# Second column half of a slot's result in the free part of the gathered rows, and weights in quarters of a group at the start of three stages

## The chip, the cores and the metric

The kernel runs on one core of a Trainium2 chip, in float32. The metric is the device time of one execution in microseconds (us). TensorE multiplies matrices, VectorE, ScalarE and GpSimd do elementwise work, and SyncE mostly issues DMAs. In rows of the profile they are PE (PEld for its weight loads), DVE, ACT, POOL and SP; a name with a q behind it is the engine's instruction queue.

## The reference, cut to what matters

One decoder block on 2048 tokens of width 1024. One projection feeds a gated mixer ("gating") and rotary attention; both go through an output projection ("mixing"), and then a mixture of 32 experts, of which each token takes 4.

```python
xn = _rmsnorm(h, norm1_g[layer])
proj = jnp.einsum('bsd,de->bse', xn, w_in[layer])
a_u, a_v, q, k, v = jnp.split(proj, cuts, axis=-1)
...
mixed = jnp.concatenate([a_out, b_out], axis=-1).astype(h.dtype)
h = h + jnp.einsum('bse,ed->bsd', mixed, w_out[layer])
hn = _rmsnorm(h, norm2_g[layer])
h = h + _moe(hn, ...)
return _rmsnorm(h, normf_g)

def _moe(xn, w_router, b_router, w_gate_up, b_gate_up, w_down, b_down):
    ...
    xs = xf[tok]                                   # rows sorted by expert
    hgu = lax.ragged_dot(xs, w_gate_up, group_sizes) + b_gate_up[e_sorted]
    gate = jnp.minimum(hgu[:, :D_FF], SWIGLU_LIMIT)
    up = jnp.clip(hgu[:, D_FF:], -SWIGLU_LIMIT, SWIGLU_LIMIT)
    act = (up + 1) * (gate * jax.nn.sigmoid(gate * SWIGLU_ALPHA))
    y = lax.ragged_dot(act, w_down, group_sizes) + b_down[e_sorted]
    y = y * gate_sorted[:, None].astype(y.dtype)
    out = jnp.zeros((t, d), y.dtype).at[tok].add(y)
```

## The kernel before

Seven stages follow one another with a barrier between them: gating (0 to 362 us of the span), rotary (to 612), attention (to 998), mixing (to about 1310), routing, experts (from about 1400 to 4105) and combine. Every engine runs its own program in order; semaphores with constant thresholds tie the programs together.

**Gating, rotary, mixing** share the class `Front`. Tokens come in 16 tiles of 128. The weights of a group (1024 x 512 columns, 2 MB) are loaded whole into `raw[n % 2]` (`load_weights`, L179), rounded to a high part on ScalarE (`weights_hi`, L186), and the rest is taken on VectorE (`weights_lo`, L199). Gating has three groups, rotary and mixing two. A tile of tokens is normalised (`scale_x`, L254), turned on TensorE (`turn_x`, L215: 8 transposes), split into high (`hi_x`, L192, ScalarE) and low (`lo_x`, L205, VectorE), and multiplied in 24 matmuls per group (`gemm`, L225), three per block of 128 rows. `gemm` of the first tile waits for its whole group of `weights_lo`. The program of TensorE for a tile turns the **next** tile first and then multiplies this one; so tile 0 is multiplied only after tile 1 has been turned. `rstd` on VectorE (L262 and the chain L105 to L111) gives the scale of a tile, and runs two tiles ahead. In gating `layer_norm` (L403 to L414) and `combine` (L421 to L427) follow on VectorE; `combine` needs `gate` (L330), which TensorE does one tile late. In rotary GpSimd adds two products (L497), and SyncE loads the rows of a later tile behind that. In mixing GpSimd sums three branches of a tile (`sum_branches`: L924, L928, L931) with coefficients that VectorE makes (`distances` L1053 and L1056, `coefficients`); then come `norm_b` (L1075 and the root chain) on VectorE, `scale_b` (L998) on ScalarE, `turn_mixed` and the matmuls.

**Experts.** A loop runs over slots (32 of them used): one expert and up to 512 of its tokens, rows in 2 to 4 tiles of 128. TensorE first does 16 gate and up units (L1633 for slots of at most 256 tokens, L1636 and L1638 for wider ones), then the down projection (L1648) in two column halves `dh`, with the next slot's rows turned (L1619) in the first half. ScalarE's `copy_out` (L1747) scales a half from PSUM into the SBUF tensor `y`; GpSimd's `scatter` (L1562) adds it to `hidden` by an indirect DMA. Both halves use the same `y`, so the second `copy_out` waits until the first scatter has landed. GpSimd issues `gather` of the next slot's rows into `xg` (L1550) between `first_half` and `rest` of its elementwise work (L1580, L1585). In slots of at most 256 tokens ScalarE also takes half of every unit out of PSUM (`rest_out`, L1726) before VectorE can (L1825). VectorE makes the lists: the token list `idx` at unit 2 (L1792), `pick` and `dest` at unit 4 (L1856, L1857, L1859), behind a wait for the scatters of the slots before.

Of the kernel before, what the change touches and what calls it, by code (L numbers as in the profile page):

```python
# [131 lines left out]

def over_tiles(eng, body, ahead=2, peeled=1):
# [13 lines left out]

class Front:


    def __init__(self, nc, ctx, sem, name, keep, g_cols, w_dram, groups, rows=None):
# [11 lines left out]
        self.raw_in = [sem(f"raw_in{g}") for g in range(n)]  # L163
# [10 lines left out]
    def load_weights(self, sp, first=0, last=None):  # L174
        for n in range(first, len(self.groups) if last is None else last):
            c0 = self.groups[n]
            if n >= 2:
                sp.wait_ge(self.w_lo, n - 1)
            sp.dma_start(self.raw[n % 2][:], self.w_dram[:, c0:c0 + W].rearrange("(k p) n -> p k n", p=P)  # L179
                         ).then_inc(self.raw_in[n], 16)  # L180


    def weights_hi(self, act, *groups):
        for n in groups:
            act.wait_ge(self.raw_in[n], 16)
            self.nc.scalar.copy(self.w[n][:, 0], self.raw[n % 2][:]).then_inc(self.w_hi, 1)  # L186
# [9 lines left out]
    def weights_lo(self, dve, *groups):  # L196
        for n in groups:
            dve.wait_ge(self.w_hi, n + 1)
            self.nc.vector.tensor_tensor(self.w[n][:, 1], self.raw[n % 2][:], self.w[n][:, 0].bitcast(F32),  # L199
                                         ALU.subtract).then_inc(self.w_lo, 1)  # L200
# [72 lines left out]
def gating_stage(nc, io, scratch, keep):  # L273
    with ExitStack() as ctx:
# [48 lines left out]
        def _(pe):  # L323
# [26 lines left out]
        def _(act):  # L350
# [35 lines left out]
            f.weights_hi(act, *range(1, len(f.groups)))  # L386
# [7 lines left out]
        def _(dve):  # L394
# [63 lines left out]
def rotary_stage(nc, io, scratch, keep):  # L458
    with ExitStack() as ctx:
# [43 lines left out]
        def _(pe):  # L503
# [25 lines left out]
        def _(act):  # L529
# [13 lines left out]
            act.wait_ge(f.g_in, 16)  # L543
# [1581 lines left out]
```

## Time and profile before

| what | value |
|---|---|
| median of 3 runs (lowest, highest) | 4226.36 us (4225.08, 4228.39) |
| the profiled execution | 4231.79 us, span 4229.9 us |
| TensorE busy, share of the span | 3811.4 us, 90% |
| VectorE / ScalarE / GpSimd busy | 2725.7 / 1881.6 / 1686.2 us |
| mean granted clock of TensorE, share of full speed | 0.951 |
| slots by tokens that TensorE multiplies: 192 / 224 / 256 / wider | 8 / 4 / 5 / 15 |
| first down matmul to the next slot's first gate matmul, 256 tokens | 25.0 to 25.6 us |
| the same, 192 tokens (the last slot left out) | 28.9 to 29.7 us |
| the same, 224 tokens | 26.6 to 28.3 us |

All rows are of one execution. A row of the timeline has the start, the length, the engine, the line, what is written and read, the shape and how many instructions are merged in it; in brackets stands how long the engine was idle before it and what ended that. The slots by width follow from how many L1633, L1636 and L1638 matmuls of each number of columns there are.

### The profile page before, as it was taken

The numbers are of one execution on the slowest core, as the hardware profiler recorded it, in microseconds if no ns is written. First come the engines' busy times: TensorE is split into PE (matmuls) and PEld (weight loads), VectorE is DVE, ScalarE is ACT, GpSimd is POOL, SyncE is SP. The second block draws the span as 40 slices with busy tenths as digits, with TensorE's granted clock in tenths as the row PEclk, the third lists the DMA queues.
The fourth block names the chain that finished last, engine by engine and source line by source line (L and its number), as shares of the span: only waits on it lengthen the run. The fifth ranks groups of instructions, "written<-read, shape, count | busy, mean of one in ns | idle before, by whom it ended". The sixth has DMA issues, their size and how long they took to land. (4 is left out here: it accounts for less than half of the span.)

```text
span 4229.9 us, 73184 instructions
## 1 busy us (share of the span) xinstructions
PE 3811.4 (90%) x21660; PEld 3344.2 (79%) x21661; DVE 2725.7 (64%) x5822; ACT 1881.6 (44%) x3489; POOL 1686.2 (40%) x1163
## 2 busy tenths in 40 slices
PE   7997988874995799999999999999999999999975
PEld 6875877774784798988988899888898989898861
DVE  7776646666996565766675566777667555557644
ACT  3222335553330345555453445565555434446543
POOL 0000133664452334544443444454444344445433
PEclk9998999997996899999999999999999999999985
DMA  3112112224440456666573656766667535657654
GB/s 121 50 40 88 45 34 59 64 74 138 162 151 32 162 166 189 208 194 189 167 234 109 191 163 179 221 209 195 193 179 231 155 114 162 172 152 223 187 131 149
DMA packets 474726, 621.96 MB, mean 147 GB/s; under 512 B 70017, under 2 KB 337026, under 8 KB 474338
## 3 DMA queue, kind: packets, MB, share of 16 engines
q1 hardware_dynamic: 420546, 495.09, 36.2%
q0 software_dynamic: 37664, 85.26, 9.7%
q10 hardware_dynamic: 16128, 38.15, 2.3%
q14 instruction: 354, 2.90, 0.2%
q8 instruction: 34, 0.56, 0.1%
HBM read 529.40 MB, written 89.03 MB: 146 GB/s over the span
## 5 line engine op out<-in xcount | busy, mean ns | idle before, releaser
L1638 PE MATMUL ex_ps_ring<-ex_xT,ex_wg 128*128 128x320 f32 (+5 forms) x4096 | 1203.1, 294 | 0.0
L1648 PE MATMUL ex_ps_y<-ex_wd,ex_actT 128*128 128x512 f32 x3888 | 951.5, 401 | 53.6 <-ACT ex_y L1747 36.6
L1636 PE MATMUL ex_ps_ring<-ex_xT,ex_wg 128*128 128x320 f32 (+2 forms) x3840 | 923.4, 326 | 9.8 <-issue 9.8
L1648 PEld LDWEIGHTS ex_ps_y<-ex_wd,ex_actT 128*128 128x128 f32 x3888 | 725.9, 190 | 229.1 <-ACT ex_y L1747 44.6
L1638 PEld LDWEIGHTS ex_ps_ring<-ex_xT,ex_wg 128*128 128x128 f32 x4096 | 775.4, 189 | 12.2
L1798 DVE TENSOR_TENSOR ex_wg<-ex_raw,ex_wg 128x1024 fp32r<-128x1024 f32 x516 | 653.9, 1267 | 165.1 <-ACT ex_wg L1690 97.6
L1636 PEld LDWEIGHTS ex_ps_ring<-ex_xT,ex_wg 128*128 128x128 f32 x3840 | 665.9, 188 | 34.1 <-issue 10.2
L1633 PE MATMUL ex_ps_ring<-ex_xT,ex_wg 128*128 128x384 f32 (+2 forms) x2176 | 683.2, 374 | 3.0 <-DVE ex_wg L1798 1.2
L1562 POOL DMA_INDIRECT hidden<-ex_y,ex_dest x162 | 268.4, 1657 | 887.5 <-ACT ex_y L1747 844.3
L1690 ACT CAST ex_wg<-ex_raw 128x1024 fp32r<-128x1024 f32 x384 | 401.1, 1044 | 344.7 <-PE ex_ps_ring L1638 344.5
L1585 POOL TENSOR_TENSOR ex_up<-ex_gate,ex_up 128x256 f32<-128x256 f32 (+2 forms) x256 | 414.3, 1621 | 282.4 <-DVE ex_up L1841 282.4
L1580 POOL TENSOR_TENSOR ex_gate<-ex_gate,ex_sig 128x256 f32<-128x256 f32 (+2 forms) x256 | 332.8, 1310 | 281.3 <-ACT ex_sig L1733 280.0
L1633 PEld LDWEIGHTS ex_ps_ring<-ex_xT,ex_wg 128*128 128x128 f32 x2176 | 408.4, 188 | 43.5 <-DVE ex_wg L1798 7.9
L1804 DVE TENSOR_TENSOR ex_wd<-ex_raw,ex_wd 128x1024 fp32r<-128x1024 f32 x256 | 342.5, 1338 | 10.8 <-ACT ex_wd L1705 10.1
L1747 ACT ACTIVATE ex_y<-ex_ps_y,ex_share 128x512 f32<-128x512 f32 x162 | 101.0, 689 | 435.1 <-PE ex_ps_y L1648 314.9
L225 PE MATMUL ga_ps_g<-ga_w,ga_xT 128*128 128x512 f32 x1152 | 271.4, 397 | 0.4 <-DVE ga_w L199 0.4
L1705 ACT CAST ex_wd<-ex_raw 128x1024 fp32r<-128x1024 f32 x256 | 268.7, 1055 | 0.6
L497 POOL TENSOR_TENSOR ro_rot<-ro_straight,ro_turned_half 128x512 f32<-128x512 f32 x32 | 41.2, 1286 | 557.2 <-DVE ro_turned_half L568 530.7
L225 PEld LDWEIGHTS ga_ps_g<-ga_w,ga_xT 128*128 128x128 f32 x1152 | 219.4, 192 | 46.3 <-DVE ga_w L199 0.9
L764 ACT ACTIVATE at_p<-at_masked,at_o 128x256 f32<-128x256 f32 (+1 forms) x384 | 172.5, 450 | 172.6 <-DVE at_o L814 167.3
L1817 DVE TENSOR_TENSOR ex_actT<-ex_up,ex_actT 128x256 fp32r<-128x256 f32 (+2 forms) x256 | 225.1, 883 | 5.5 <-ACT ex_actT L1738 5.1
L1733 ACT ACTIVATE ex_sig<-ex_gate 128x256 f32<-128x256 f32 (+2 forms) x256 | 121.3, 474 | 196.6 <-DVE ex_gate L1827 114.4
(265 smaller groups left out, 5226.2 us busy)
## 6 DMA issues: line engine op xcount, KB each, us to landing
ex_raw<-in_w_gate_up SPq DMA_DIRECT2D x258, 1024.0 KB, 5.7
ex_raw<-in_w_down SPq DMA_DIRECT2D x128, 1024.0 KB, 4.9
branches<-at_o ACTq DMA_DIRECT2D x48, 264.0 KB, 2.1
mi_rows<-branches SPq DMA_DIRECT2D x16, 792.0 KB, 6.2
at_v<-values SPq DMA_DIRECT2D x48, 256.0 KB, 3.0
ga_x<-in_x SPq DMA_DIRECT2D x16, 512.0 KB, 3.3
ro_x<-in_x SPq DMA_DIRECT2D x16, 512.0 KB, 3.3
mi_x<-in_x SPq DMA_DIRECT2D x16, 512.0 KB, 3.3
```

Source lines behind the costliest of these rows:

```text
L225: ins = pe.matmul(out, self.xT[tile.p][:, a, k, :], self.w[n][:, b, k, :], start=(m == 0), stop=(m == 3 * KD - 1))
L1562: g.indirect_dma_start(out=scratch["h"].rearrange("r (h c) -> (r h) c", h=2), out_offset=bass.IndirectOffsetOnAxis(ap=dest[:, j, half:half ...
L1580: g.tensor_tensor(gate[:, f % 4, 0:width], gate[:, f % 4, 0:width], sig[f % 2][:, 0:width], ALU.mult).then_inc(swish_ready, 1)
L1585: g.tensor_tensor(up[f % 2][:, 0:width], gate[:, f % 4, 0:width], up[f % 2][:, 0:width], ALU.mult).then_inc(act_ready, 1)
L1633: pe.matmul(halves(ring[i])[:, :, 0:width], hi, xT[:, :, k, 0:width], start=first, stop=False)
L1636: pe.matmul(ring[i][:, 0:width], hi, xT[:, b, k, 0:width], start=(first and b == 0), stop=False)
L1638: ins = pe.matmul(ring[i][:, 0:width], lo, xT[:, 0, k, 0:width], start=False, stop=last)
L1648: ins = pe.matmul(psY[j][:], actT[:, a, FU * fp + f, j * P:(j + 1) * P], wD[fp][:, b, f, :], start=(fp == 0 and m == 0), stop=(fp == DUNIT ...
L1690: nc.scalar.copy(wG[n % BUFFERS][:, 0], gate_up_unit(n)).then_inc(w_hi, 1)
L1705: nc.scalar.copy(wD[d % BUFFERS][:, 0], down_unit(d)).then_inc(w_hi, 1)
L1798: v.tensor_tensor(wG[n % BUFFERS][:, 1], gate_up_unit(n), wG[n % BUFFERS][:, 0].bitcast(F32), ALU.subtract).then_inc(w_lo, step)
L1804: v.tensor_tensor(wD[d % BUFFERS][:, 1], down_unit(d), wD[d % BUFFERS][:, 0].bitcast(F32), ALU.subtract).then_inc(w_lo, 1)
```

## The change

- Experts: the first column half of a slot's result stays in `y`, the second goes to `xg[:, :, 0:HALF]`, the left half of the gathered rows, whose contents have been turned by then. `copy_out` waits for the scatters of all slots before, at its first half alone. `gather` gets a wait for the same scatters. `pick` and `dest` are made at unit 8 in place of unit 4.
- `Front`: weights are loaded, rounded and subtracted in four quarters of a group (2 of the 8 row blocks each); `gemm` of the first tile waits quarter by quarter. A quarter of group 2 is loaded as soon as the same quarter of group 0 is split.
- The first tile: two quarters of the weights, then tile 0's `hi_x` and `lo_x`, then the other two (in mixing: all of group 0 before it, and of group 1 two quarters before and two behind). TensorE multiplies group 0 of tile 0 before it turns tile 1.
- A small activation with the stage's function (`warm`) runs as soon as the gains are in.
- Mixing: gains first, then tile 0's rows, weight group 0, tile 1's rows, group 1 and the small loads; on VectorE the split of group 0 comes between tile 0's and tile 1's coefficients.

```diff
 class Front:
-        self.raw_in = [sem(f"raw_in{g}") for g in range(n)]
+        self.warmed = sb("warmed", [P, KD])
+        self.raw_in = [[sem(f"raw_in{g}_{c}") for c in range(CHUNKS)] for g in range(n)]
...
     def load_weights(self, sp, first=0, last=None):
...
-            if n >= 2:
-                sp.wait_ge(self.w_lo, n - 1)
-            sp.dma_start(self.raw[n % 2][:], ...).then_inc(self.raw_in[n], 16)
+            for c in range(CHUNKS):
+                if n >= 2:
+                    sp.wait_ge(self.w_lo, CHUNKS * (n - 2) + c + 1)
+                sp.dma_start(self.raw[n % 2][:, c * KC:(c + 1) * KC, :], ...
+                             ).then_inc(self.raw_in[n][c], 16)
+    def warm(self, act, func):
+        act.wait_ge(self.g_in, 16)
+        self.nc.scalar.activation(self.warmed[:], self.g[:], func)
+    def weights_hi(self, act, n, chunks=range(CHUNKS)):
+        for c in chunks:
+            act.wait_ge(self.raw_in[n][c], 16)
+            part = slice(c * KC, (c + 1) * KC)
+            self.nc.scalar.copy(self.w[n][:, 0, part, :], self.raw[n % 2][:, part, :]).then_inc(self.w_hi, 1)
...
     def gemm(self, pe, tile, n, out):
-        if isinstance(tile.t, int) and tile.t == 0:
-            pe.wait_ge(self.w_lo, n + 1)
         for k in range(KD):
+            if first_tile(tile) and k % KC == 0:
+                pe.wait_ge(self.w_lo, CHUNKS * n + k // KC + 1)
@@ gating_stage (rotary the same, with ACT.Copy and range(2) groups)
             def body(tile):
-                if tile.has(1):
+                late = first_tile(tile)
+                if tile.has(1) and not late:
                     f.turn_x(pe, tile.at(1))
                 pe.wait_ge(f.lo_ready, tile.t + 1)
                 for n, read in ((AV, vg_ready), (V, vo_ready), (U, ug_ready)):
+                    if late and n == V:
+                        f.turn_x(pe, tile.at(1))
...
-            act.wait_ge(f.g_in, 16)
+            f.warm(act, ACT.Gelu_apprx_tanh)
             f.scale_x(act, Tile(0, 0))
-            f.weights_hi(act, 0)
+            f.weights_hi(act, 0, range(2))
             f.hi_x(act, Tile(0, 0))
+            f.weights_hi(act, 0, range(2, CHUNKS))
             f.scale_x(act, Tile(0, 1))
...
-            f.weights_lo(dve, 0)
+            f.weights_lo(dve, 0, range(2))
             f.lo_x(dve, Tile(0, 0))
+            f.weights_lo(dve, 0, range(2, CHUNKS))
@@ mixing_stage, SyncE
+            f.load_gains(sp)
             load(Tile(0, 0))
+            f.load_weights(sp, last=1)
             load(Tile(0, 1))
-            f.load_gains(sp)
-            f.load_weights(sp)
+            f.load_weights(sp, first=1)
+            sp.dma_start(wr[:], io["w_router"]).then_inc(wr_in, 16)
+            load_x(Tile(0, 0))
...
@@ mixing_stage, VectorE
-            for tile in (Tile(0, 0), Tile(0, 1)):
-                distances(tile)
-                coefficients(tile)
+            distances(Tile(0, 0))
+            coefficients(Tile(0, 0))
+            f.weights_lo(dve, 0)
+            distances(Tile(0, 1))
+            coefficients(Tile(0, 1))
             norm_b(Tile(0, 0))
-            f.weights_lo(dve, 0)
+            f.weights_lo(dve, 1, range(2))
             f.lo_x(dve, Tile(0, 0))
-            f.weights_lo(dve, 1)
+            f.weights_lo(dve, 1, range(2, CHUNKS))
@@ experts_stage
+        results = (y, xg[:, :, 0:HALF])
             def gather(s, width):
+                if not isinstance(s, int):
+                    pool.wait_ge(y_out, OPEN_DMA + 32 * ST * (s - 1))
...
-                        in_=y[:, j, :], ...
+                        in_=results[half][:, j, :], ...
             def copy_out(s, dh, width):
-                act.wait_ge(y_out, OPEN_DMA + 16 * ST * (2 * s + dh))
                 if dh == 0:
+                    act.wait_ge(y_out, OPEN_DMA + 32 * ST * s)
...
-                    nc.scalar.mul(y[:, j, :], psY[j][:], share[:, j:j + 1])...
+                    nc.scalar.mul(results[dh][:, j, :], psY[j][:], share[:, j:j + 1])...
@@ VectorE's before_turn
-                    if n == 4:
+                    if n == 8:
                         dve.wait_ge(y_out, OPEN_DMA + 32 * ST * s)
```

## Rows read from the trace of the kernel before

**Rows 1.** Busy time by engine in the experts stage; columns: stretch, length, PE, PEld, DVE, ACT, POOL, PEclk, DMA, GB/s
```profile
1420.00:4130.00 2710.00, 2628.87 (x14593) 2350.12 (x14593) 1704.73 (x2268) 1346.96 (x1973) 1227.64 (x832) 0.99 0.61 180
```

**Rows 2.** Timeline of the start of gating
```profile
10.46 1.28 ACT L254 ACT_TABLE_LOAD   x1 [10.33 <-DVE ga_stat L111]
...
12.89 3.61 ACT L186 CAST ga_w<-ga_raw 128x4096 fp32r<-128x4096 f32 x1
...
13.55 0.16 DVE L111 SCALAR_TENSOR_TENSOR ga_stat<-ga_work 128x1 f32<-128x1 f32 x1
...
16.53 4.43 DVE L199 TENSOR_TENSOR ga_w<-ga_raw,ga_w 128x4096 fp32r<-128x4096 f32 x1 [2.83 <-ACT ga_w L186]
...
23.18 1.94 PE L215 MATMUL ga_psT<-ident,ga_xn 128*128 128x128 f32 x8 [8.19 <-DVE ga_xT L205]
...
24.77 11.95 PE L225 MATMUL ga_ps_g<-ga_w,ga_xT 128*128 128x512 f32 x48
...
45.72 16.60 PE L225 MATMUL ga_ps_g<-ga_w,ga_xT 128*128 128x512 f32 x72
...
64.16 0.69 DVE L414 TENSOR_TENSOR ga_vn<-ga_vc,ga_ln_b 128x512 f32<-128x512 f32 x1 [0.94 <-PE ga_ps_mix L330]
```

**Rows 3.** Timeline of VectorE in gating: the low part of tiles 3 and 7
```profile
72.53 2.16 DVE L205 SCALAR_TENSOR_TENSOR ga_xT<-ga_psT,ga_g,ga_xT 128x128 fp32r<-128x128 f32 x8 [3.43 <-ACT ga_xT L192]
...
156.30 2.16 DVE L205 SCALAR_TENSOR_TENSOR ga_xT<-ga_psT,ga_g,ga_xT 128x128 fp32r<-128x128 f32 x8 [3.77 <-ACT ga_xT L192]
```

**Rows 4.** Timeline of rotary: its first tiles and the turn of tile 4
```profile
386.62 11.94 PE L225 MATMUL ro_ps_q<-ro_w,ro_xT 128*128 128x512 f32 x48
387.00 2.17 ACT L192 ACTIVATE ro_xT<-ro_psT,ro_g 128x128 fp32r<-128x128 f32 x8 [2.06 <-PE ro_psT L215]
...
394.83 1.15 ACT L254 ACTIVATE ro_xn<-ro_x,ro_stat 128x1024 f32<-128x1024 f32 x1 [5.66 <-DVE ro_stat L111]
...
399.18 11.17 PE L225 MATMUL ro_ps_q<-ro_w,ro_xT 128*128 128x512 f32 x48
...
424.54 1.09 PE L215 MATMUL ro_psT<-ident,ro_xn 128*128 128x128 f32 x8 [0.65 <-ACT ro_xn L254]
```

**Rows 5.** Timeline of the start of mixing
```profile
1009.38 2.76 POOL L924 TENSOR_TENSOR mi_scaled<-mi_rows,mi_coef 128x1536 f32<-128x1536 f32 x1 [27.23 <-DVE mi_coef L1067]
1009.43 2.75 DVE L1056 TENSOR_TENSOR mi_diff<-mi_low,mi_rows 128x24 f32<-128x24 f32 x1
...
1021.68 4.42 DVE L199 TENSOR_TENSOR mi_w<-mi_raw,mi_w 128x4096 fp32r<-128x4096 f32 x1
...
1040.04 12.88 PE L225 MATMUL mi_ps_h<-mi_w,mi_xT 128*128 128x512 f32 x48
```

**Rows 6.** Waits in the experts stage; columns: us in total, times, longest
```profile
ACT ex_y L1747 <- DMA hidden<-ex_y,ex_dest: 120.2, 12, 11.5
...
PE ex_ps_y L1648 <- ACT ex_y L1747: 36.6, 31, 3.7
```

**Rows 7.** Timeline of one slot of 192 tokens (the fourth)
```profile
1683.18 0.43 DVE L1825 TENSOR_TENSOR ex_gate<-ex_ps_ring,ex_gate 128x256 f32<-128x256 f32 x1 [7.77 <-ACT ex_gate L1726]
...
1692.60 0.70 DVE L1856 COPY ex_pick<-picks 128x4 uint32 x1
1693.21 0.16 DVE L1857 COPY ex_dest<-targets 128x4 uint32 x1
...
1703.53 2.01 POOL L1550 DMA_INDIRECT ex_xg<-hidden_scaled,ex_idx  x1 [0.16 <-issue]
...
1705.37 0.29 DVE L1827 TENSOR_SCALAR ex_gate<-ex_gate 128x256 f32<-128x256 f32 x1
...
1745.86 1.27 ACT L1747 ACTIVATE ex_y<-ex_ps_y,ex_share 128x512 f32<-128x512 f32 x2 [10.07 <-DMA hidden<-ex_y,ex_dest]
```

**Rows 8.** TensorE after an idle stretch in the experts stage: timeline, and a window behind it
```profile
3197.20 12.97 PE L1648 MATMUL ex_ps_y<-ex_wd,ex_actT 128*128 128x512 f32 x48 [3.68 <-ACT ex_y L1747]
...
3198.00:3200.00 2.00, 2.00 (x6) 1.61 (x5) 2.00 (x4) 1.15 (x2) 1.35 (x1) 0.50 1.10 346
```

More of the change, by code:

```diff
@@ L130, in at, with first_tile @@
         return Tile(self.i + j // 2, j % 2)
+def first_tile(tile):
+    return isinstance(tile.t, int) and tile.t == 0
 def over_tiles(eng, body, ahead=2, peeled=1):
@@ L193, in hi_x, with weights_lo @@
         ins.then_inc(self.hi_ready, 1)
[L196 to L200, printed above, removed]
+    def weights_lo(self, dve, n, chunks=range(CHUNKS)):
+        for c in chunks:
+            dve.wait_ge(self.w_hi, CHUNKS * n + c + 1)
+            part = slice(c * KC, (c + 1) * KC)
+            self.nc.vector.tensor_tensor(self.w[n][:, 1, part, :], self.raw[n % 2][:, part, :],
+                                         self.w[n][:, 0, part, :].bitcast(F32), ALU.subtract).then_inc(self.w_lo, 1)
     def lo_x(self, dve, tile):
@@ L379, in body @@
                     finish(tile.at(-1))
-            act.wait_ge(f.g_in, 16)
+            f.warm(act, ACT.Gelu_apprx_tanh)
             f.scale_x(act, Tile(0, 0))
-            f.weights_hi(act, 0)
+            f.weights_hi(act, 0, range(2))
             f.hi_x(act, Tile(0, 0))
+            f.weights_hi(act, 0, range(2, CHUNKS))
             f.scale_x(act, Tile(0, 1))
-            f.weights_hi(act, *range(1, len(f.groups)))
+            for n in range(1, len(f.groups)):
+                f.weights_hi(act, n)
             over_tiles(act, body, peeled=2)
@@ L444, in _ @@
             f.rstd(dve, Tile(0, 1))
-            f.weights_lo(dve, 0)
+            f.weights_lo(dve, 0, range(2))
             f.lo_x(dve, Tile(0, 0))
-            f.weights_lo(dve, *range(1, len(f.groups)))
+            f.weights_lo(dve, 0, range(2, CHUNKS))
+            for n in range(1, len(f.groups)):
+                f.weights_lo(dve, n)
             dve.wait_ge(ws_in, 16)
@@ L513, in body @@
             def body(tile):
-                if tile.has(1):
+                late = first_tile(tile)
+                if tile.has(1) and not late:
                     f.turn_x(pe, tile.at(1))
@@ L517, in body @@
                 for n in range(2):
+                    if late and n:
+                        f.turn_x(pe, tile.at(1))
                     wait(pe, products, 2 * tile.t - 1 + n)
@@ L541, in body @@
                     keep_heads(tile.at(-1))
-            act.wait_ge(f.g_in, 16)
+            f.warm(act, ACT.Copy)
             f.scale_x(act, Tile(0, 0))
-            f.weights_hi(act, 0)
+            f.weights_hi(act, 0, range(2))
             f.hi_x(act, Tile(0, 0))
+            f.weights_hi(act, 0, range(2, CHUNKS))
             f.scale_x(act, Tile(0, 1))
-            f.weights_hi(act, *range(1, len(f.groups)))
+            for n in range(1, len(f.groups)):
+                f.weights_hi(act, n)
             over_tiles(act, body)
@@ L580, in _ @@
             f.rstd(dve, Tile(0, 1))
-            f.weights_lo(dve, 0)
+            f.weights_lo(dve, 0, range(2))
             f.lo_x(dve, Tile(0, 0))
-            f.weights_lo(dve, *range(1, len(f.groups)))
+            f.weights_lo(dve, 0, range(2, CHUNKS))
+            for n in range(1, len(f.groups)):
+                f.weights_lo(dve, n)
             over_tiles(dve, body)
@@ L968, in body @@
             def body(tile):
-                if tile.has(1):
+                late = first_tile(tile)
+                if tile.has(1) and not late:
                     turn_mixed(tile.at(1))
@@ L972, in body @@
                 for n in range(2):
+                    if late and n:
+                        turn_mixed(tile.at(1))
                     wait(pe, h_halves, 2 * tile.t + n - 1)
@@ L1026, in body @@
                     keep_hidden(tile.at(-1))
-            act.wait_ge(f.g_in, 16)
+            f.warm(act, ACT.Exp)
             weights(Tile(0, 0))
+            f.weights_hi(act, 0)
             weights(Tile(0, 1))
-            f.weights_hi(act, 0)
             scale_b(Tile(0, 0))
+            f.weights_hi(act, 1, range(2))
             f.hi_x(act, Tile(0, 0))
-            f.weights_hi(act, 1)
+            f.weights_hi(act, 1, range(2, CHUNKS))
             scale_b(Tile(0, 1))
@@ L1564, in scatter @@
                         out_offset=bass.IndirectOffsetOnAxis(ap=dest[:, j, half:half + 1], axis=0),
-                        in_=y[:, j, :], in_offset=None, compute_op=ALU.add).then_inc(y_out, 16 if j < tiles - 1 else 16 * (ST - tiles + 1))
+                        in_=results[half][:, j, :], in_offset=None, compute_op=ALU.add).then_inc(y_out, 16 if j < tiles - 1 else 16 * (ST - tiles + 1))
             def shares(s, tiles):
```

17 lines of the change are left out of this document (6 added, 11 removed).

## The prediction, made before the change was run

> **What bounds the kernel now.** I read the waits of TensorE first, then the timeline of the starts of gating, rotary and mixing, then the experts slot by slot. In the experts stage TensorE is busy for 2628.87 of 2710 us at a granted clock of 0.99 [rows 1], so only its few stalls can be had there; the largest is 36.6 us behind ScalarE's `copy_out` [rows 6]. At the start of gating TensorE stands idle until 24.8 us [rows 2], and rotary and mixing begin alike [rows 4, 5]. The question in those stages is not how early the first matmul starts, but which chain sets the pace behind it.
>
> **Gating.** Now: ScalarE waits for the first root until 10.46, loads a table (1.28), scales tile 0, and only behind the whole cast of group 0 (3.61) comes the high part of tile 0; VectorE subtracts 4.43, then lo_x (2.16 [rows 3]), and tile 1 must be turned before the matmuls begin at 24.77 [rows 2]. After: `warm` puts the table load before 10.3, so tile 0 is scaled by 11.6 and turned by 13.6 (1.94). A quarter costs 3.61/4 = 0.90 on ScalarE and 4.43/4 = 1.11 on VectorE, about 0.95 and 1.15 with its own issue. ScalarE: two quarters to 13.5, hi_x (2.17 [rows 4]) to 15.8. VectorE is done with its second root at 13.7, two quarters to 16.1, lo_x to 18.3. So the first matmul starts at 18.3, 6.5 us earlier. Group 0 costs 24/72 of 16.60 = 5.5 us at full clock, and some 1.9 more for a clock that starts at half (the first 48 took 11.95, not 11.1, after slow transposes of 1.94 that warmed it). It ends at 25.8, tile 1 is turned by 26.9, groups 1 and 2 (11.1) end at 38.2. The quarters of groups 0 to 2 are split at 20.7, 25.3 and 29.9, ahead of their matmuls. Now tile 0 ends at 42.9 (three groups back from 45.72, less the 2.8 of ug, scale and turn): **-4.6 us**. Does it last? The pace later is not TensorE's: lo_x comes every 20.94 us (from 72.53 to 156.30, four tiles), each time after an idle 3.4 to 3.8 us behind ScalarE [rows 3]. That is a loop between VectorE and ScalarE. What starts it is `combine` of tile 0, behind L414, which waits 0.94 for TensorE's `gate`, behind the matmuls of tile 1 [rows 2]. So it inherits TensorE's 4.6, not VectorE's 6.9. Bounds: -3 (slower clock) to -6.9.
>
> **Rotary.** The same sums give a first matmul at about 380.8, 5.8 before 386.62 [rows 4]. But tile 1 is now turned behind group 0 of tile 0: 380.8 + 7.6 + 1.0 = 389.4, where it was 387.0 (hi_x starts at once at 387.00). From there the chain is unchanged: high, low, the root of tile 2 and its scale, 387.0 to 394.83 + 1.15 = 396.0, so 9.0 us. Now those 9.0 lie under 48 matmuls that end at 398.5; then they begin 2.4 later and end at 398.4, while tile 0's matmuls end at 395. TensorE gains 3.5 us and gives all of it back waiting for tile 2: its next matmuls start at 399.5 where they now start at 399.18. It gets worse by two things. An idle stretch of 3.68 us let the granted clock fall to 0.50 and made 48 matmuls take 12.97 in place of 11.17, 1.8 more [rows 8, 4]; the same is likely here. And the rows of tile 3 are loaded only when GpSimd has added tile 0, which is some 1.5 late by the same chain; the loop has no slack for it (tile 4 is already waited for, 0.65 [rows 4]). Without the clock +1.2, with it +2.8: I take **+2.8**; ends -1 and +3.5.
>
> **Mixing.** Let N be the end of tile 0's norm_b, now 1021.65, just ahead of the split of group 0 at 1021.68 [rows 5]. Behind N: scale 0.7, turn 1.9, high 2.2, low 2.2, so first matmul at N + 7.3, group 0 of tile 0 with its slow clock to N + 15.3, turn of tile 1, group 1 to N + 22.1; tile 1's chain through norm_b of tile 2 lets its matmuls start at N + 26.2. Now they start 13.5 after 1040.04, at N + 31.9: -5.7. N itself moves: tile 0's rows come first and let GpSimd begin 2.6 earlier, at 1006.8 instead of 1009.38 (my estimate: now VectorE starts only when the gains are in, behind both tiles' rows). But VectorE's four quarters now stand in the middle of GpSimd's three sums, and the two exclude each other: L1056, a subtraction of 24 columns, took 2.75 beside L924's 2.76 [rows 5]. In alternation: 1006.8 + 2.76 + 4 x 1.15 + 2 x 1.3 = 1016.8; tile 1's coefficients to 1018.2; norm_b against GpSimd's second sum 6.8, as now; N = 1025.0, +3.35. The split itself, once hidden beside the turn, is on the path. Sum -2.3, and 0.6 back for a clock that falls in a 3 us gap before tile 2: **-1.7**; ends -5.7 (no exclusion) and +1.5.
>
> The Trainium skill's page SBUF — State Buffer, section "SBUF: two separate sides", says the same of the pair of ports that VectorE and GpSimd share, and counts a VectorE instruction with two SBUF inputs among those that exclude a reading GpSimd; L199 is one. By the rule the quarters block; without it N would be 1021.7 and mixing would gain 5. The trace agrees (2.75 beside 2.76).
>
> **Experts, second half in xg.** The wait goes that ScalarE now has 12 times, 120.2 us [rows 6]. Nearly all of that is TensorE's down half, which it waits for anyway: at 1745.86 the copy starts 1.02 us behind TensorE's last down matmul [rows 7], undisturbed ones 0.36 behind. The excess over 0.36 of the 12 is 4.9 us together, and only four slots with it (0.08, 0.25, 0.24, 0.19) are followed by a narrow slot (at most 256 tokens). That matters because a wide slot has four split units in hand and no stall in its gate phase, while a narrow one starts its VectorE with ScalarE's `rest_out` (idle 7.77, then no gap to the end of the slot [rows 7]). So -0.8. The new wait of `gather` costs nothing: those scatters were issued before `first_half`. GpSimd has nothing else behind it in that time; if they were late, the gather and the activations of pair 2 would be. The second half's wait at its last slot is on TensorE.
>
> **Experts, lists at unit 8.** Three VectorE instructions, 1.0 us (0.70 + 0.16 + 0.17; the first ends with GpSimd's product) move behind unit 7 [rows 7]. In the 12 slots of 192 and 224 tokens VectorE has no gap between units 4 and 15, so its own end stays; but units 4 to 7, GpSimd's products for them and its gather come 1.0 earlier, and GpSimd's last product, which releases ScalarE and so `copy_out` (the 36.6 us), 0.5 earlier, bounded by VectorE's last up unit. I take 0.4 x 12 = **-4.6**; ends -13 (all 1.0, and two clock falls spared) and +6 (0.5 lost per slot to new collisions). With the above, experts -5.4.
>
> **Sum.** -4.6 + 2.8 - 1.7 - 5.4 = -8.9, less some 0.4 for instructions of their own: **-8.5**. 4231.8 - 8.5 = 4223.3 for the profiled execution, which is 5.4 above the median; so 4226.4 - 8.5 = **4217.9**. A measurement of this kernel can tell 0.2%, 8.5 us, from no change; the forecast lies on that line.
>
> **Rivals.** (a) *The late turn costs rotary nothing and ports don't collide*: starts carry through, gating -6, rotary -3, mixing -5.7, experts -5: -20, 4207. For it: first matmuls do start 6 us earlier. Against: the 9.0 us chain [rows 4] and 2.75 for 24 columns [rows 5]. Chance 0.12. (b) *Only the starts change*: experts' stalls are bound by VectorE's work, which isn't less: -0.8 there, total -4, 4222. For it: VectorE without a gap. Chance 0.35. (c) *The lists meet the gather*: at unit 8 GpSimd issues indirect DMAs of 2.01 us each, two or more [rows 7]; pick, and then each dest instruction, may wait for one, and VectorE, gapless in 12 slots, ends 2 us later: +24 - 4 = +20, 4246. It decides once they lose more than the 0.5 that GpSimd gains. Against: a clamp (L1827) inside one of those DMAs took 0.29 [rows 7]. Chance 0.05. (d) *The free half isn't free in time*, the gather waiting for scatters: no row shows one that late; below 0.02, within (c).
>
> The same page, section "Who interferes with whom", says that a VectorE copy of one SBUF input can hold both port pairs and so meets GpSimd. The trace agrees for products (pick 0.70 against dest's 0.16 [rows 7]); by that rule alone (c) would be likelier, as descriptor writing is GpSimd work too.
>
> **Chances.** Forecast 0.46, (a) 0.12, (b) 0.35, (c) with (d) 0.07. The forecast is halved by the line of 0.2%: faster 0.12 + 0.25 + a tenth of (b) = 0.42; slower 0.05; the same 0.53. The range that leaves out 2 in 10: 4208 (nearly (a)) to 4228 (the bad ends of rotary, mixing and experts together).
>
> **What would show it.** First L225 of gating at 18.3, of rotary at 380.8 less the shift; second tile's matmuls of rotary no earlier, with an idle stretch of some 3.5 us and a low clock before them; L924 and L199 of mixing interleaved, N + 7.3; no ScalarE wait for scatters; the stall of L1648 behind L1747 down from 36.6 to about 31. It is wrong if rotary's second tile starts earlier, if gating's loop does not inherit 4.6, or if down phases of 192 tokens stay at 29 us or grow.

## The result, and the profile after

| | before | after |
|---|---|---|
| median of 14 runs each, us | 4225.98 (4220.56 to 4230.67) | 4237.11 (4231.64 to 4242.99) |
| profiled execution, us | 4231.79 | 4237.45 |
| its span, us | 4229.9 | 4235.5 |
| first to last matmul of the slots, us | 1407.58 to 4096.7 | 1391.41 to 4100.7 |

The changed kernel is **slower** by 11 us: ratio 1.0026, 95% interval 1.0019 to 1.0033. The forecast was 4217.9, range 4208 to 4228: it was wrong in sign, and the result lies outside its range.

I compared stage by stage first, from the timeline of TensorE. Gating, whose first matmul was forecast at 18.3 and comes at 17.91; line 242 is the old 225, line 232 the old 215 [rows 2]:

```profile
17.91 7.84 PE L242 MATMUL ga_ps_g<-ga_w,ga_xT 128*128 128x512 f32 x24 [4.46 <-DVE ga_xT L222]
25.59 1.04 PE L232 MATMUL ga_psT<-ident,ga_xn 128*128 128x128 f32 x8
26.38 11.15 PE L242 MATMUL ga_ps_g<-ga_w,ga_xT 128*128 128x512 f32 x48
39.26 1.10 PE L232 MATMUL ga_psT<-ident,ga_xn 128*128 128x128 f32 x8 [1.72 <-ACT ga_xn L271]
40.11 16.61 PE L242 MATMUL ga_ps_g<-ga_w,ga_xT 128*128 128x512 f32 x72
```

Tile 1 starts at 40.11 where it started at 45.72. VectorE's lo_x of the fourth tile, which sets the pace behind, follows (67.26 where [rows 3] have 72.53):

```profile
67.26 2.16 DVE L222 SCALAR_TENSOR_TENSOR ga_xT<-ga_psT,ga_g,ga_xT 128x128 fp32r<-128x128 f32 x8 [3.77 <-ACT ga_xT L208]
```

Rotary, the same engine. The second tile's matmuls start at 391.48; before it was 399.18 [rows 4], with gating's end 7.7 later in that execution. So they come no earlier within the stage, behind an idle stretch of 3.48 (3.5 was forecast), and take 12.57 for 11.17:

```profile
372.60 7.98 PE L242 MATMUL ro_ps_q<-ro_w,ro_xT 128*128 128x512 f32 x24 [4.51 <-DVE ro_xT L222]
380.41 1.04 PE L232 MATMUL ro_psT<-ident,ro_xn 128*128 128x128 f32 x8
381.21 5.73 PE L242 MATMUL ro_ps_q<-ro_w,ro_xT 128*128 128x512 f32 x24
390.41 1.41 PE L232 MATMUL ro_psT<-ident,ro_xn 128*128 128x128 f32 x8 [3.48 <-ACT ro_xn L271]
391.48 12.57 PE L242 MATMUL ro_ps_q<-ro_w,ro_xT 128*128 128x512 f32 x48
```

Mixing: first GpSimd (line 955 is the old 924, then the sum's two other lines), then VectorE's last step of norm_b and its split, then TensorE. GpSimd's second and third line took 2.13 and 2.12 in the middle of VectorE's quarters and 1.26 later, without them. N, the end of norm_b, is 1014.60, the first matmul N + 7.35 and the second tile's N + 25.2 (forecast N + 7.3 and N + 26.2) [rows 5]:

```profile
997.08 2.76 POOL L955 TENSOR_TENSOR mi_scaled<-mi_rows,mi_coef 128x1536 f32<-128x1536 f32 x1 [24.00 <-DVE mi_coef L1102]
999.92 2.13 POOL L959 TENSOR_TENSOR mi_partial<-mi_scaled 128x512 f32<-128x512 f32 x1
1002.12 2.12 POOL L962 TENSOR_TENSOR mi_bo<-mi_partial,mi_scaled 128x512 f32<-128x512 f32 x1
...
1011.21 1.26 POOL L959 TENSOR_TENSOR mi_partial<-mi_scaled 128x512 f32<-128x512 f32 x1
```

```profile
1014.44 0.16 DVE L111 SCALAR_TENSOR_TENSOR mi_bst<-mi_work 128x1 f32<-128x1 f32 x1
1016.39 2.36 DVE L216 TENSOR_TENSOR mi_w<-mi_raw,mi_w 128x1024 fp32r<-128x1024 f32 x2 [1.79 <-ACT mi_w L202]
```

```profile
1021.95 7.59 PE L242 MATMUL mi_ps_h<-mi_w,mi_xT 128*128 128x512 f32 x24 [4.51 <-issue]
1029.38 1.04 PE L232 MATMUL mi_psT<-ident,mi_mixed 128*128 128x128 f32 x8
1030.17 5.71 PE L242 MATMUL mi_ps_h<-mi_w,mi_xT 128*128 128x512 f32 x24
1038.88 1.29 PE L232 MATMUL mi_psT<-ident,mi_mixed 128*128 128x128 f32 x8 [3.00 <-issue]
1039.82 0.78 PE L242 MATMUL mi_ps_h<-mi_w,mi_xT 128*128 128x512 f32 x1
```

So the fronts gained, more than forecast, and the slots start 16.2 us earlier (some of it is this pair of executions; over eight and eight it is 9). The loss is all in the **experts stage**: 2689.1 us became 2709.3. The twelve slots of 192 and 224 tokens lose 20.7 us together, and the other twenty gain 0.6. The loss is uneven: five of the twelve (indices 3, 11, 17, 19 and 29, counted from 0) lose 3.0 to 5.4 each, 20.5 together, and the other seven between -1.9 and +1.9. The twentieth slot (index 19, 224 tokens) went from 67.38 to 72.81. Its down phase on TensorE, lines 1688 and 1659 for the old 1648 and 1619; first one of its four like groups of 12 matmuls before, then the phase after:

```profile
3031.57 3.02 PE L1648 MATMUL ex_ps_y<-ex_wd,ex_actT 128*128 128x512 f32 x12
```

```profile
3022.74 3.03 PE L1688 MATMUL ex_ps_y<-ex_wd,ex_actT 128*128 128x512 f32 x12
3028.68 1.02 PE L1659 MATMUL ex_ps_ring<-ident,ex_xg 128*128 128x128 f32 x6 [2.91 <-DVE ex_xT L1851]
3030.21 5.49 PE L1688 MATMUL ex_ps_y<-ex_wd,ex_actT 128*128 128x512 f32 x12 [0.51 <-DVE ex_wd L1844]
3035.50 1.25 PE L1659 MATMUL ex_ps_ring<-ident,ex_xg 128*128 128x128 f32 x6
3036.69 11.41 PE L1688 MATMUL ex_ps_y<-ex_wd,ex_actT 128*128 128x512 f32 x48
```

TensorE waits 2.91 for `x_low`, VectorE's low part of the next slot's turned rows, and the 12 matmuls behind that take 5.49 where they took 3.02: the granted clock from 3030.2 to 3035.5 is 0.50.

The waits of the whole run show the same. ScalarE's wait for scatters (120.2, 12 times [rows 6]) is not there any more, and TensorE's stall behind `copy_out` went from 36.6 to 27.6:

```profile
ACT ex_y L1787 <- PE ex_ps_y L1688: 43.5, 24, 3.3
PE ex_ps_y L1688 <- ACT ex_y L1787: 27.6, 30, 3.1
```

But two other stalls of TensorE grew, one behind `x_low` and one behind the low part of the gate weights, both made by VectorE. Before:

```profile
PE ex_ps_ring L1619 <- DVE ex_xT L1811: 6.1, 5, 2.4
PE ex_ps_ring L1633 <- DVE ex_wg L1798: 1.2, 4, 0.5
```

and after:

```profile
PE ex_ps_ring L1659 <- DVE ex_xT L1851: 15.3, 6, 2.9
PE ex_ps_ring L1673 <- DVE ex_wg L1838: 9.1, 17, 1.6
```

VectorE's lists at unit 8 wait for nobody, 0.70, 0.16 and 0.22, and the kernel with the lists alone (lists_only, below) is faster. Rival (c) is not it:

```profile
3000.79 0.70 DVE L1896 COPY ex_pick<-picks 128x4 uint32 x1
3001.41 0.16 DVE L1897 COPY ex_dest<-targets 128x4 uint32 x1
3001.60 0.22 DVE L1899 TENSOR_SCALAR ex_dest<-ex_dest 128x4 uint32<-128x4 uint32 x1
```

What is different stands at the start of each slot, on ScalarE: first the copies of the slot before, then, with nothing to wait for that the profile shows, the first `rest_out` (line 1726, now 1766). The twentieth slot before:

```profile
2980.88 1.84 ACT L1747 ACTIVATE ex_y<-ex_ps_y,ex_share 128x512 f32<-128x512 f32 x3 [14.68 <-PE ex_ps_y L1648]
2985.38 0.47 ACT L1726 ACTIVATE ex_gate<-ex_ps_ring,ex_bias 128x256 f32<-128x256 f32 x1 [2.65 <-issue]
```

and after:

```profile
2975.38 1.84 ACT L1787 ACTIVATE ex_xg<-ex_ps_y,ex_share 128x512 f32<-128x512 f32 x3 [14.63 <-PE ex_ps_y L1688]
2981.75 0.47 ACT L1766 ACTIVATE ex_gate<-ex_ps_ring,ex_bias 128x256 f32<-128x256 f32 x1 [4.53 <-issue]
```

An idle time of 2.65 became 4.53. It is so in every slot of up to 256 tokens: behind the copies of two tiles 3.3 to 3.7 before and 4.6 to 4.9 after, of three tiles 2.6 to 2.8 and 4.2 to 4.6, of four 1.9 and 3.2. A narrow slot starts its VectorE with this instruction and has little or no gap behind it, as the prediction said. The five slots of 256 tokens have the same delay and lose nothing. Between copies and `rest_out` ScalarE jumps back to the head of its loop over the slots.

### The profile page after: what moved, and what is told of

It is laid out like the page before. It is cut to its first block and busy times, and to the rows that moved or that the text cites. A ratio compares the mean times of both kernels' runs of the same rounds, so it can differ in the third digit from the quotient of the medians.

```text
span 4235.5 us, 73244 instructions
## 1 busy us (share of the span) xinstructions
PE 3818.1 (90%) x21660; PEld 3342.5 (79%) x21661; DVE 2725.3 (64%) x5843; ACT 1880.1 (44%) x3512; POOL 1686.7 (40%) x1163
## 3 DMA queue, kind: packets, MB, share of 16 engines
q14 instruction: 355, 2.91, 0.2%
## 5 line engine op out<-in xcount | busy, mean ns | idle before, releaser
L1688 PE MATMUL ex_ps_y<-ex_wd,ex_actT 128*128 128x512 f32 x3888 | 958.7, 403 | 44.6 <-ACT ex_y L1787 27.6
L1673 PEld LDWEIGHTS ex_ps_ring<-ex_xT,ex_wg 128*128 128x128 f32 x2176 | 408.3, 188 | 53.7 <-DVE ex_wg L1838 17.1
L1602 POOL DMA_INDIRECT hidden<-ex_y,ex_dest x81 | 135.5, 1672 | 537.0 <-ACT ex_y L1787 522.1
L1602 POOL DMA_INDIRECT hidden<-ex_xg,ex_dest x81 | 125.3, 1547 | 355.4 <-ACT ex_xg L1787 327.1
L1787 ACT ACTIVATE ex_xg<-ex_ps_y,ex_share 128x512 f32<-128x512 f32 x81 | 50.4, 686 | 394.2 <-PE ex_ps_y L1688 394.2
```

Source lines behind the costliest of these rows:

```text
L1602: g.indirect_dma_start(out=scratch["h"].rearrange("r (h c) -> (r h) c", h=2), out_offset=bass.IndirectOffsetOnAxis(ap=dest[:, j, half:half ...
L1673: pe.matmul(halves(ring[i])[:, :, 0:width], hi, xT[:, :, k, 0:width], start=first, stop=False)
L1688: ins = pe.matmul(psY[j][:], actT[:, a, FU * fp + f, j * P:(j + 1) * P], wD[fp][:, b, f, :], start=(fp == 0 and m == 0), stop=(fp == DUNIT ...
```

## The experiments

Each ran beside the kernel before on the same chip. "Experts" is the time from the first gate matmul to the last matmul of the slots in the run's profile.

### Which edit loses: one part at a time, and one instruction put back

The expectations name three theories: A, the loss belongs to the edit of `copy_out`; B, to the lists at unit 8; C, to any move of ScalarE's program. front_only has gating, rotary and mixing of the change with the old experts stage. The other three:

```diff
 # xg_only: the fronts of before, and the experts stage of the change but for this line
-                    if n == 8:
+                    if n == 4:
 # lists_only: kernel before
-                    if n == 4:
+                    if n == 8:
 # met_wait: the changed kernel
+                act.wait_ge(y_out, OPEN_DMA + 32 * ST * s)
                 if dh == 0:
-                    act.wait_ge(y_out, OPEN_DMA + 32 * ST * s)
```

> Only the edits of gating, rotary and mixing; the experts stage is that of before. In the changed kernel's profile the first gate matmul of experts comes 16.2 us earlier (1391.4 for 1407.6) and the stage then loses 20.2 us up to the start of its last slot. Theory A (the loss belongs to the edit of copy_out: after each slot ScalarE's first rest_out comes 4.5 us after the copies for 2.6 to 3.7 before): the stage is as before, so the whole is 16 us shorter, about 4210, and rest_out stands at 4.8 us (three tiles) and 5.2 (two tiles) behind a slot's start. Theory B (the lists of unit 8 meet the gather): the same 4210. Theory C (any move of ScalarE's program costs the slots something): rest_out is late here too, about 4230.

> Only the second half in xg, with the gather's wait; lists at unit 4, fronts of before. Theory A: all of the loss is here, experts +18 to +20, so 4244 to 4246, rest_out at 6.3 to 6.7 us behind a slot's start. Theory B: no loss, 4225, as my forecast had it (-0.8). Theory C: somewhere between, by chance of the address.

> Only the lists at unit 8; all else as before. Theory A: rest_out is not late (4.8 and 5.2 us), and what is left is the lists' own effect: my forecast had -4.6, so 4221; the bounds were -13 and +6. Theory B: +20, 4246, with late ends of VectorE in the slots of 192 and 224 tokens.

> The changed kernel with one instruction put back into the second copy_out of a slot: a wait for scatters of the slot before that were done long ago, so that it holds nothing up, but ScalarE's block has the same instructions as in before. Theory A in its form that the missing instruction itself matters (what ScalarE has at hand when it goes back to the top of its loop): rest_out is back at 4.8 to 5.2 us, experts get their 18 to 20 us back, total about 4218. Theory B, or a theory in which the place of the result (xg for y) matters: 4237, rest_out at 6.3 to 6.7.

| | median, us | ratio, 95% interval | experts |
|---|---|---|---|
| front_only | 4239.06 | 1.0027 (1.0016 to 1.0038) | 2707.1 |
| xg_only | 4224.91 | 1.0000 (0.9991 to 1.0009) | 2687.9 |
| lists_only | 4219.48 | 0.9985 (0.9976 to 0.9994) | 2681.4 |
| met_wait | 4237.28 | 1.0025 (1.0016 to 1.0034) | 2713.1 |

Theories A and B fall at once. The edits that touch no line of the experts stage lose 18.0 us in it. Neither experts edit loses by itself: the lists gain 7.8 in the stage and 0.15% of the whole (forecast: 4.6 us), and xg cannot be told from nothing (1.2 us less in one profile, forecast 0.8; the whole is the same, and before_shift10 below, which has the old experts stage, took 2.0 more). met_wait puts back the one instruction that `copy_out` lost, and stays slow. `rest_out` stands at 6.4 to 6.9 us behind a slot's start in front_only (once 9.0, and 6.1 where four tiles went before) and at 4.4 to 5.1 in xg_only. What is left is theory C: the fronts give ScalarE 20 instructions more, and its slot loop stands that much later in its program.

### The place of ScalarE's code

Only instructions of no effect are added, where ScalarE waits some 70 us for the experts' weights:

```diff
             nc.scalar.activation(power[:], shifted[:], ACT.Exp).then_inc(exp_ready, 1)
+            for _ in range(N):
+                act.sem_inc(padded, 1)
```

> The kernel before, with 20 semaphore increments of no effect added to ScalarE's program in the routing stage, where it waits for some 70 us: no work of the experts stage changes, but its code stands 20 instructions later, as in the changed kernel (the head of ScalarE's slot loop is its instruction 1013 for 993). The run with the new fronts alone lost 18.0 us in experts though it has the old experts code. Theory P (the place of ScalarE's code decides how long it has to fetch instructions after it jumps back to the loop's head): rest_out comes 6.3 to 6.8 us behind a slot's start for 4.8 to 5.3, experts +18, in all about 4243. Rival Q (the fronts leave something else behind: data in other places, an engine or queue in another phase): nothing changes, 4226, rest_out at 4.8 to 5.3.

> The changed kernel with 108 such increments: the loop's head at instruction 1121, 128 behind that of before. The trace shows instruction transfers of 8 KB, which is 128 instructions of 64 bytes by the bytes and packets of its queue. Theory P with that grain: rest_out back at 4.7 to 5.2 us, experts 2680 to 2690 for 2709, in all about 4237 - 25 = 4212. Theory P with a grain of 256: no return, or some third value. Rival Q: 4237.

> The changed kernel with 236 increments: the loop's head at 1249, 256 behind that of before. Theory P returns rest_out to 4.7 to 5.2 us here with either grain (128 or 256), so about 4212. Rival Q: 4237, or worse for the added instructions.

> The changed kernel with 54 increments: the loop's head at 1067, 74 behind that of before, in no simple relation to it. Theory P: rest_out at a third value or at one of the two; it says where the bad places lie. Rival Q: 4237.

> ScalarE's code 10 instructions later: the loop head at 1003, between the good 993 and the bad 1013. Late (6.2 to 6.8 us) if the bad range begins by then, else 4.8 to 5.3 us.

> The kernel before with ScalarE's code 148 instructions later: the head of the slot loop at 1141, 128 behind the bad place 1013. If the code is fetched in blocks of 128 instructions (the 8 KB of one instruction transfer), rest_out comes 6.2 to 6.8 us behind a slot's start and experts take 2706; if in blocks of 256, 4.8 to 5.3 us and 2689.

> ScalarE's code 276 instructions later: the loop head at 1269, 256 behind the bad place. With blocks of 128 or of 256 rest_out is late again, 6.2 to 6.8 us, experts 2706. If it is not, no such period exists, and the bad place depends on something else.

"Loop head at" counts the instructions ahead of ScalarE's slot loop in its program; the argument uses only the differences.

| | loop head at | idle ahead of rest_out, twentieth slot | experts | median, us (ratio) |
|---|---|---|---|---|
| before | 993 | 2.65 | 2689.1 | 4225.98 |
| before_shift10 | 1003 | 2.68 | 2691.1 | 4226.54, one run |
| before_shift20 | 1013 | 4.57 | 2706.2 | 4244.70 (1.0044; 1.0030 to 1.0057) |
| before_shift148 | 1141 | 4.56 | 2706.7 | 4245.83, one run |
| before_shift276 | 1269 | 4.56 | 2705.4 | 4242.66, one run |
| after | 1013 | 4.53 | 2709.3 | 4237.11 (1.0026; 1.0019 to 1.0033) |
| after_shift54 | 1067 | 2.58 | 2689.1 | 4219.09 (0.9987; 0.9978 to 0.9996) |
| after_shift108 | 1121 | 2.71 | 2689.3 | 4217.13 (0.9982; 0.9973 to 0.9991) |
| after_shift236 | 1249 | 2.59 | 2689.1 | 4217.94 (0.9981; 0.9972 to 0.9990) |

Twenty increments in an idle stretch make the kernel before 19 us slower, and eleven of the twelve slots lose 0.6 to 2.6 each. The timeline of ScalarE in before_shift20 shows the same stretch as the changed kernel:

```profile
2983.18 1.84 ACT L1750 ACTIVATE ex_y<-ex_ps_y,ex_share 128x512 f32<-128x512 f32 x3 [14.67 <-PE ex_ps_y L1651]
2989.59 0.47 ACT L1729 ACTIVATE ex_gate<-ex_ps_ring,ex_bias 128x256 f32<-128x256 f32 x1 [4.57 <-issue]
```

and more of them on top of the change take it away (after_shift108):

```profile
2964.85 1.84 ACT L1790 ACTIVATE ex_xg<-ex_ps_y,ex_share 128x512 f32<-128x512 f32 x3 [14.57 <-PE ex_ps_y L1691]
2969.39 0.47 ACT L1769 ACTIVATE ex_gate<-ex_ps_ring,ex_bias 128x256 f32<-128x256 f32 x1 [2.71 <-issue]
```

The bad place comes back with 128 instructions (1013, 1141, 1269) and is not yet reached at 1003. That is a step in which instructions move: the page of the changed kernel has 2.91 MB in 355 packets on one of its two instruction queues, 8.2 KB each, which is 64 bytes for each of 128 instructions (the other queue's 34 packets hold 16 KB each; whose they are is not shown).

```profile
q14 instruction: 355, 2.91, 0.2%
```

The Trainium skill's page "Runtime: NRT & Kernel Launch", section "Instruction fetch mechanics", says that an engine holds two blocks of its program, fetches the next one in sequence, and that a taken branch to a block that it doesn't hold stalls it until the block has come. The runs agree in kind: a stall with no releaser at a jump back, which depends on the place alone. They differ from the page's block of 256 instructions, and the measurement decides: 128.

The traces show where ScalarE stands still. At its loop's head it loads two entries of a table in memory (`table_entry`, L1371 before, L1408 after). In the twentieth slot these two loads start 0.6 apart before:

```profile
L1371 ACTq TENSOR_LOAD <-table x2: 273/278/283, 2983.9 to 2984.5; - x2
```

and 1.9 apart after, where the second also takes 943 ns:

```profile
L1408 ACTq TENSOR_LOAD <-table x2: 276/610/943, 2978.3 to 2980.2; - x2
```

The hole lies between the sixth and the seventh instruction of the loop. In the six kernels with the bad place (after, front_only, met_wait, before_shift20, 148 and 276) it is there in all 31 passes, 1.3 to 1.6 us long (once 2.5); in the other twelve it is 0.03 in all 31. In each bad pass an instruction transfer of 8192 bytes starts between 0.2 us before the hole and its end, and ScalarE goes on 0.9 to 1.3 us after that transfer has landed. In the good kernels a transfer mostly starts at the same moment, and ScalarE runs on beside it. So at the bad place the loop's head is cut by the border of a block, and ScalarE, behind its jump, waits for a second block. The transfers carry no engine's name; that this one is ScalarE's is read from its being there in all 186 bad passes. Counted on, the border lies 16 instructions behind a head at 1003 and 26 behind one at 993, and is not felt there. Rival Q, something that the fronts leave behind, is excluded by before_shift20.

### The place of VectorE's code

With ScalarE put right, 2689 was still 8 us above lists_only, and the whole 5 to 7 above the 4212 that I expected. TensorE's stall behind the gate weights was back at 2.9, but that behind `x_low` was still 13.8. In the slot of index 29 after_shift54 follows lists_only to 0.1 us up to VectorE's first `x_low`:

```profile
3899.80 1.23 DVE L1841 TENSOR_TENSOR ex_wg<-ex_raw,ex_wg 128x1024 fp32r<-128x1024 f32 x1 [2.27 <-ACT ex_wg L1740]
3902.77 1.02 DVE L1854 TENSOR_TENSOR ex_xT<-ex_ps_ring,ex_xT 128x384 fp32r<-128x384 f32 x2 [1.74 <-issue]
```

The fronts moved VectorE's code by 21 instructions. both_shifted puts 107 more ahead of its slot loop, beside ScalarE's 108; fronts_shifted does the same to front_only; before_vshift21 moves VectorE's code alone:

```diff
+            for _ in range(107):
+                dve.sem_inc(shifted, 1)
             for n in range(BUFFERS):
                 split_gate_up(n, 2 * n + 2, 2)
```

> The changed kernel with ScalarE's code 108 instructions later and VectorE's 107 (increments of no effect at the start of its experts program), so that both slot loops stand 128 behind those of before. With ScalarE's alone put right (three runs) the experts stage takes 2689.1 to 2689.3, as before the change, while the lists alone give 2681.4 and xg alone 2687.9: some 9 us are missing, and in the slot of index 29 the two traces agree to 0.1 us up to VectorE's first x_low of the down phase, which then starts 1.74 us later with nothing that it waits for. Theory P (the same for VectorE's code, which the new fronts moved by 21): that gap goes, experts 2680 to 2682, in all about 4209. Rival R (xg and the lists spoil each other): experts stay at 2689, 4217.

> The new fronts with the experts stage of before, both engines' code shifted in the same way: the effect of the fronts by themselves. Stage by stage the traces so far give gating -6.8, rotary +1.0, mixing -2.9, up to the first gate matmul -1.3, so about -9.5: 4216, with experts at 2689. By the terms of my forecast it would be -3.5: 4222.

> The kernel before with VectorE's code alone 21 instructions later, as in the changed kernel. Theory P: the late x_low (1.7 us) comes in every slot ahead of which VectorE enters that code at the wrong place, and costs the narrow slots something between 0.5 and 1.7 each: experts +5 to +15, in all 4231 to 4240. Rival R: 4226.

| | median, us | ratio, 95% interval | experts |
|---|---|---|---|
| both_shifted | 4211.85 | 0.9966 (0.9952 to 0.9980) | 2681.0 |
| fronts_shifted | 4219.07 | 0.9985 (0.9976 to 0.9994) | 2688.9 |
| before_vshift21 | 4224.45 | 0.9999 (0.9990 to 1.0008) | 2688.3 |

In both_shifted the gap is gone, in this slot and in all, and the stall behind `x_low` is 5.9:

```profile
3898.79 1.23 DVE L1842 TENSOR_TENSOR ex_wg<-ex_raw,ex_wg 128x1024 fp32r<-128x1024 f32 x1 [2.26 <-ACT ex_wg L1741]
3899.93 1.01 DVE L1855 TENSOR_TENSOR ex_xT<-ex_ps_ring,ex_xT 128x384 fp32r<-128x384 f32 x2
```

Rival R falls: xg and the lists do not spoil each other, 2681.0 is what the lists alone give. fronts_shifted is the worth of the fronts alone: 6.2 us less than the kernel before, where my forecast's terms gave 3.5 and the stages' profiles had promised 9.5.

My expectation for before_vshift21 (+5 to +15) missed: the gap of 1.5 to 1.7 is there in four slots (indices 8, 14, 16, 21), and costs nothing; in after_shift54 it is in five others (3, 11, 17, 22, 29) and costs 8. In the changed kernel it is in 3, 11, 17, 19 and 29 (1.7 to 1.9), the very five that lose 3.0 to 5.4. The traces say what it is: each time VectorE stands ahead of the branch that chooses the code for a class of slot (L1378 before, L1415 after), two instruction transfers of 8192 bytes start meanwhile, and it goes on 1.4 to 1.5 us after the later one has landed. The four are slots of 192 or 224 tokens ahead of a slot of at most 256; the others stand ahead of one of 320 or 384. Why the lists' place decides between these two kinds, and why the gap is free in one kernel, stays open.

### The late turn

early_turn is both_shifted with the second tile of rotary turned ahead of the first tile's matmuls again; early_turn_both does so in mixing too.

```diff
             def body(tile):
-                late = first_tile(tile)
+                late = False
```

> As both_shifted, but rotary turns its second tile ahead of the first tile's matmuls, as before the change. My forecast priced the late turn at 2.4 us of chain and 1.8 us of clock (an idle stretch of 3.5 us, which the changed kernel's trace shows as 3.48). By it this run is 2 to 4 us shorter than both_shifted. Rival: the early turn waits for the scaled second tile before any matmul can start, so the first matmul moves back by as much as the second tile gains, 0 to 1 us.

> As early_turn (4204.6), with mixing's second tile also turned ahead of the first tile's matmuls. If mixing's late turn costs what rotary's did (3.7 to 4.9 us), the whole is about 4201. Rival: in mixing the second tile's norm_b ends so late (some 10 us behind the first tile's) that an early turn makes TensorE wait for it before it starts at all; then the first matmuls stand where they stood before the change and it is the same or up to 5 us longer, 4205 to 4210.

early_turn took **4204.57**, ratio 0.9954 (0.9941 to 0.9968): the lowest median of all, 0.5% below the kernel before, and 7.3 us below both_shifted where I expected 2 to 4. Its experts stage is that of both_shifted (2681.5 for 2681.0), so what the edit moves of TensorE's code does nothing there. Its rotary, on TensorE:

```profile
366.31 1.97 PE L232 MATMUL ro_psT<-ident,ro_xn 128*128 128x128 f32 x8 [19.80 <-ACT ro_xn L271]
373.47 1.97 PE L232 MATMUL ro_psT<-ident,ro_xn 128*128 128x128 f32 x8 [5.19 <-ACT ro_xn L271]
375.09 12.04 PE L242 MATMUL ro_ps_q<-ro_w,ro_xT 128*128 128x512 f32 x48
386.96 1.03 PE L232 MATMUL ro_psT<-ident,ro_xn 128*128 128x128 f32 x8
387.75 11.16 PE L242 MATMUL ro_ps_q<-ro_w,ro_xT 128*128 128x512 f32 x48
```

The first matmul is 2.5 us later than in the changed kernel (375.09 for 372.60), the second tile's 3.7 earlier (387.75 for 391.48), with no idle stretch between. The granted clock over the second tile's matmuls is 1.00 where the changed kernel has 0.88 behind its idle stretch; the first window is of the changed kernel, the second of early_turn (columns as in [rows 1]):

```profile
391.50:404.00 12.50, 12.50 (x52) 10.19 (x51) 7.85 (x28) 3.33 (x9) 1.57 (x2) 0.88 0.14 47
```

```profile
387.80:399.00 11.20, 11.20 (x53) 9.25 (x52) 7.72 (x28) 3.33 (x9) 1.29 (x1) 1.00 0.14 53
```

early_turn_both took 4207.35, ratio 0.9959 (0.9945 to 0.9973), which by itself is not clear of early_turn. Its mixing is 308.3 us for early_turn's 305.6, and above all eight of the late turn's (305.3 to 306.8, table below). There the rival was right: the late turn pays, by some 2.5 us in this one profile.

## Why the prediction was wrong

Stages by their last matmul on TensorE, mean and extremes over the profiles, us. The last column has two: early_turn and early_turn_both.

| | old fronts (8) | new, late turn (8) | difference | forecast | early turn in rotary |
|---|---|---|---|---|---|
| gating, from the start | 353.0 (351.6 to 354.1) | 346.6 (346.0 to 348.9) | -6.4 | -4.6 | 346.5, 345.9 |
| rotary | 246.6 (246.0 to 248.2) | 247.5 (246.3 to 248.9) | +0.9 | +2.8 | 242.7, 241.4 |
| attention | 393.3 (391.3 to 395.4) | 393.7 (392.6 to 396.7) | +0.4 | 0 | 392.9, 393.4 |
| mixing | 308.9 (307.4 to 311.3) | 305.9 (305.3 to 306.8) | -3.0 | -1.7 | 305.6, 308.3 |
| from there to the first slot | 100.5 (100.2 to 100.9) | 99.6 (98.9 to 100.5) | -0.9 | 0 | 100.0, 100.7 |

- **Gating** was right in mechanism, and mis-sized. The first matmul came 0.4 earlier than forecast and tile 0 ended at 37.5 for 38.2; tile 1 started 5.6 earlier. VectorE's loop inherited it (5.3 at its fourth tile), as said, in place of 4.6. Where the stage's other 1.1 of 6.4 come from is not shown.
- **Rotary.** Every sign that was named came: no earlier second tile, 3.48 idle, low clock. The size was +0.9 for +2.8. In that pair of executions its matmuls took 1.4 longer than full speed, not 1.8; that the load of the fourth tile costs 1.5 more was not seen apart. The two runs with the early turn show what the late one costs: 5 to 6 us of the stage.
- **Mixing.** N moved by 2.0, not 3.35 (from the last matmul of attention, 26.4 before and 28.4 after); 0.6 of the difference is that GpSimd began 3.2 earlier in that measure, not 2.6. Behind N the sum held to 0.05 and 1.0. The collision of VectorE's quarters and GpSimd's sums is there (2.13 for 1.26).
- **Experts, the edits.** xg -1.2 for -0.8, within what profiles of one experts stage differ by; lists -7.8 for -4.6, inside its bounds of -13 and +6. The even share, 0.4 in each of 12 slots, was not how it came: four slots became 2.9 to 3.3 us shorter (indices 8, 14, 16, 21), and the others moved by up to 1.3, most of them upward.
- **The step that failed** is the last line of the sum, "less some 0.4 for instructions of their own". It priced what the new instructions take to run, and not that they push all later code of their engine. ScalarE's 20 put its slot loop at a bad place: +17.1 in experts with nothing else changed (before_shift20), and with VectorE's 21 and the lists, which bring the gaps at `x_low` with them, 2709.3 for 2681.0: 28 us. No rival held it, and the range had no room for it. One of its own signs of being wrong came: down phases of 192 tokens grew, to 30.2 to 31.5 us in three slots.
- **Small slips** that change nothing: 42.9 less 38.2 is 4.7, not 4.6, and the parts of the chance of "faster" add up to some 0.39, not 0.42.

In whole runs: 4237.11 less 4211.85 is 25.3 us for the place of code; with that put right the change gains 13 to 14, where 8.5 was forecast. The median of after_shift108 is 0.8 from the forecast, but by two misses that cancel: its fronts gained more, and a gap at `x_low` still took back what the experts edits give. That closeness is luck.

## What to carry to other kernels

An instruction added to an engine's program moves every later loop of that engine. Where an engine without slack jumps back once per pass, look in the profile for an idle time by "issue" behind the jump, and compare it between the two kernels before anything else; if it changed, shift the loop with instructions of no effect in an idle stretch (54 were enough for ScalarE here) before judging the edit. A forecast for an edit that changes an instruction count ahead of such a loop should carry a term for it in both directions; here, from a good place, it was 0 to +25 us.

A turn moved behind the first matmuls starts the first tile earlier and the second tile's chain later: it pays where the second tile's rows come late anyhow (mixing), and costs where they are ready (rotary). In gating the early turn was not tried with the new code.

## What the runs showed that was not expected

- 20 instructions of no effect, in an idle stretch some 90 us ahead of the loop, cost 19 us; 10 cost nothing, and 148 and 276 cost about as much as 20.
- ScalarE's idle time at the jump has two values behind copies of three tiles: 2.6 to 2.9 us, and 4.5 to 4.6 (once per run 4.0 to 4.2). Neither is free: the good place has 2.6 too.
- A gap of VectorE of 1.7 to 1.9 us can cost TensorE more than itself: in the twentieth slot of the changed kernel TensorE idled 2.91 us, and the 12 matmuls behind that ran at a granted clock of 0.50 and took 2.5 longer.
- The first gate matmul came anywhere from 1399.2 to 1407.6 in eight executions with the same fronts, so a single pair of profiles (16.2 apart) overstated the fronts' gain by 7 us. Stage times from one pair are to be read with that in mind.
